# Moving the channel projections of layer 0 from the opening stage into the decode turns of a hybrid decoder kernel

### Which function is being tuned?

```python
z = h @ w_in_a[j]                       # 1024 -> 2560
q, k, v, xr, gr = jnp.split(z, SPLIT_A, axis=-1)
if is_sample:                           # 8 requests, 4096 past keys each
    k_past = cache_k[j, page_table].reshape(nb, -1, N_ATT_HEADS, 2, ATT_HD)
    v_past = cache_v[j, page_table].reshape(nb, -1, N_ATT_HEADS, 2 * ATT_HD)
    o = diff_attn_sample(q, k, v, k_past, v_past, rel_bias, lam)
else:                                   # 4 heads x 4 blocks of 128 queries
    o = diff_attn_prompt(q, k, v, rel_bias, lam)
xc, rbuf = causal_dwconv(xr, buf0, rg_conv_w[j], rg_conv_b[j])
hr, h_last = rglru(xc, h0, ...)
rg = hr * jax.nn.gelu(gr)
mix = jnp.concatenate([o.reshape(nb, t, ATT_WIDTH), rg], axis=-1) @ w_out_a[j]
```

### Which lines change?

The two channel blocks become 16 units, one in each tick of a list in turns 0 and 1 (8 matmul groups of one bank each per turn). The query and key transposes become 8 units in ticks 28 to 35. The first prompt block moves from tick 7 to tick 37, and the 16 blocks lie 5.25 ticks apart up to tick 116. EARLY falls from 72 to 48, 26 key pieces are placed in the first 32 ticks, and the remaining 54 in the next 80.

```diff
-EARLY = (DEC + 1) // 2 * NG + NG // 2
+EARLY = 3 * NG
...
 def keys_by(tick):
 
-    return min(DEC * NG, EARLY + -(-(DEC * NG - EARLY) * (tick + 1) // (TICKS - NG)))
+    first = min(tick + 1, 2 * NG)
+    return min(DEC * NG, EARLY + -(-26 * first // (2 * NG)) +
+               -(-(DEC * NG - EARLY - 26) * (tick + 1 - first) // (TICKS - 3 * NG)))
...
+CHANNEL_TICKS = [0, 1, 3, 4, 5, 7, 8, 10, 12, 14, 16, 18, 20, 22, 25, 27]
+SPREAD_TICKS = [28 + i for i in range(2 * TILES)]
+LOGIT_TICKS = [37 + (21 * n + n // 15) // 4 for n in range(HEADS * TILES)]
...
+            if now in CHANNEL_TICKS:
+                order.append(("channels", CHANNEL_TICKS.index(now)))
+            if now in SPREAD_TICKS:
+                order.append(("queries_keys", SPREAD_TICKS.index(now)))
...
-            n = 2 * turn
-            if turn < DEC:
-                if n == 0 and tick == 7:
-                    order.append(("logits", 0))
-                if tick in (8, 12) and n + tick // 4 - 1 < HEADS * TILES:
-                    order.append(("logits", n + tick // 4 - 1))
-                if tick in (9, 13):
-                    order.append(("weights", n + (tick == 13)))
-                if tick in (10, 14):
-                    order.append(("outputs", n + (tick == 14)))
+            for what, behind in (("logits", 0), ("weights", 2), ("outputs", 3)):
+                if now - behind in LOGIT_TICKS:
+                    order.append((what, LOGIT_TICKS.index(now - behind)))
...
-            if turn >= 1 and tick == (1 if turn == DEC else 5) and n % TILES == 0:
-                order.append(("headnorm", n // TILES - 1))
+            for h in range(HEADS):
+                if now == LOGIT_TICKS[TILES * h + TILES - 1] + 6:
+                    order.append(("headnorm", h))
...
-        for _ in range(2):
-            tlayout(abank, act_bank_full, na)
-
         pe.wait_ge(consts, 16 * 7)
-        pe.wait_ge(act_bank_free, na[0])
-        for t in range(TILES):
-            for part in range(2):
-                b = abank()
-                for h in range(HEADS):
-                    m = pe.transpose(b[:, h * P:(h + 1) * P], z[:, t, part * AW + h * P:part * AW + (h + 1) * P],
-                                     ident[:, :])
-                m.then_inc(act_bank_full, 1)
...
+        held = {}
+
+        def channels(u):
+
+            c, half = divmod(u % (2 * RB), 2)
+            if u % (2 * RB) == 0:
+                held[0] = wblock()
+            b = abank()
+            for k in range(KD):
+                m = pe.matmul(b[:, 0:HALF], held[0][:, k, c * P:(c + 1) * P], hT[:, k, half * HALF:(half + 1) * HALF],
+                              start=(k == 0), stop=(k == KD - 1))
+            m.then_inc(act_bank_full, 1)
+            if u % (2 * RB) == 2 * RB - 1:
+                pe.wait_ge(act_bank_full, na[0])
+                pe.sem_inc(weights_used, 1)
+
+        def queries_keys(u):
+            t, part = divmod(u, 2)
+            b = abank()
+            for h in range(HEADS):
+                m = pe.transpose(b[:, h * P:(h + 1) * P], z[:, t, part * AW + h * P:part * AW + (h + 1) * P], ident[:, :])
+            m.then_inc(act_bank_full, 1)
...
+            if n == 0:
+                pe.wait_ge(act_bank_free, A_QK)
```

More of the change, by code:

```diff
@@ L506, in program @@
     A_K = 2 * (TILES + 1) + 2 + DEC + TILES + 2 + 3
-    A_QB = 2 * (TILES + 1) + 3 * (TILES + 2) + 2 * 2 * RB + 2 * TILES + DEC + 1 + 2 * HEADS
+    A_QB = 2 * (TILES + 1) + 3 * (TILES + 2) + DEC + 1 + 2 * HEADS
+    A_QK = A_QB + 2 * 2 * RB + 2 * TILES
     A_PEER = 2 * (TILES + 1) + PH + 1 + HC // 4 * (2 * TILES - 1) + DT + 2 + AHEAD
-    A_CG = A_QB + 2 * HEADS * TILES + 4 * RB + A_PEER + 2 * (TILES + 1) + 2 * KD
+    A_CG = A_QK + 2 * HEADS * TILES + 4 * RB + A_PEER + 2 * (TILES + 1) + 2 * KD
     A_BG = A_CG + 2 * KD
@@ L947, in _ @@
         mine = dict(maximum=maximum, spread=spread, values=values, logits=logits, outputs=outputs, headnorm=headnorm,
-                    gates=gates, totals=totals, turned=turned)
+                    gates=gates, totals=totals, turned=turned, channels=channels, queries_keys=queries_keys)
         for what, k in attention_order():
@@ L1258, in _, with channels, queries_keys @@
                 head_bias(2 * j)
-        for j in range(2):
-            if j == 1:
[L1262 to L1282, removed]
+        def channels(u):
+            j, c = divmod(u // 2, RB)
+            b = take()
+            if u == 2 * RB:
+                act.wait_ge(stored, 16 * HEADS)
+            if j == 1:
+                act.copy(grT[:, c, u % 2 * HALF:(u % 2 + 1) * HALF], b[:, 0:HALF]).then_inc(act_bank_free, 1)
+            elif u % 2 == 0:
+                act.copy(xp[:, c, RGC - 1:RGC - 1 + HALF], b[:, 0:HALF]).then_inc(act_bank_free, 1)
+            else:
+                step(act.copy(xp[:, c, RGC - 1 + HALF:RGC - 1 + SEQ], b[:, 0:SEQ - HALF]))
+                act.copy(xd[:, c, :, RGC - 1], b[:, SEQ - HALF:HALF]).then_inc(act_bank_free, 1)
+        def queries_keys(u):
+            t, part = divmod(u, 2)
+            b = take()
+            dst = (qT if part == 0 else kT)[:, :, cols(t)]
+            src = b[:, :].rearrange("p (h c) -> p h c", h=HEADS)
+            act.mul(dst, src, HD ** -0.5 if part == 0 else 1.0).then_inc(act_bank_free, 1)
         b = take()
@@ L1354, in _ @@
         mine = dict(subtract=subtract, keep=keep, logits=logits, outputs=outputs, headnorm=headnorm, gelu=gelu,
-                    gates=gates, decays=decays)
+                    gates=gates, decays=decays, channels=channels, queries_keys=queries_keys)
         for what, k in attention_order():
@@ L1744, in conv @@
             if c == 0:
+                dve.wait_ge(act_bank_free, A_QK)
                 dve.wait_ge(outputs_stored, 16 * 4)
```

### What did one profiled run look like?

One profiled execution on the slowest core, in us unless ns is written; L12 is line 12 of the kernel. 1 busy time (PEld: TensorE's weight loads), 2 busy tenths in 40 slices (PEclk: granted clock), 3 DMA queues, 4 the chain that ended last, 5 costly groups with the idle time before them and its releaser, 6 DMA issues.

```text
span 3443.5 us, 58272 instructions
## 1 busy us (share of the span) xinstructions
PE 3035.7 (88%) x18074; PEld 2023.3 (59%) x18074; DVE 2647.2 (77%) x5849; ACT 414.7 (12%) x992; POOL 1632.3 (47%) x1448
## 2 busy tenths in 40 slices
PE   7976677998777999999998998998778999999997
PEld 3542223887534666666655884887534666666554
DVE  7987763578999888888777033578999888888777
ACT  2112230212100000000000100112100000000000
POOL 4766740010177666677664000010177666667564
PEclk9975668999898999999999999999899999999998
DMA  7889975132399999999999228132499999999998
GB/s 265 300 302 330 323 268 163 51 117 98 125 400 393 406 410 410 404 410 410 409 410 359 78 74 141 56 117 98 146 409 403 409 409 410 393 409 410 409 410 328
DMA packets 299986, 1021.71 MB, mean 297 GB/s; under 512 B 57806, under 2 KB 59254, under 8 KB 296639
## 3 DMA queue, kind: packets, MB, share of 16 engines
q0 software_dynamic: 188928, 687.95, 51.7%
q1 hardware_dynamic: 79792, 323.58, 24.3%
q10 hardware_dynamic: 31118, 8.21, 2.5%
HBM read 1013.91 MB, written 5.72 MB: 296 GB/s over the span
## 4 chain that ended last, share of the span: by engine, by line
PE 41%; DMA 22%; DVE 15%; issue 14%; POOL 5%; ACT 1%; DVEq 1%; POOLq 0%; ACTq 0%
DMA hn<-peer_v_in,area 9%; PE ps L809 7%; PE ps L1100 6%; PE ps L1091 5%; PE ps L972 5%; DMA area<-peer_u_in,area 4%; PE ps L1023 4%; DMA hn<-peer_u_in,area 4%; PE ps L797 3%; DMA area<-peer_v_in,area 3%; PE ps L766 2%; DVE area L2054 2%; PE ps L984 2%; POOL area L654 2%; PE ps L1011 2%
## 5 line engine op out<-in xcount | busy, mean ns | idle before, releaser
L654 POOL DMA_INDIRECT area<-peer_u_in,area x396 | 489.5, 1236 | 878.0 <-DVE area L2054 409.6
L1100 PE MATMUL ps<-area 128*128 128x512 f32 x1600 | 742.8, 607 | 34.1 <-DVE area L2042 33.6
L1091 PE MATMUL ps<-hT,area 128*128 128x256 f32 x3200 | 723.3, 379 | 0.0
L1091 PEld LDWEIGHTS ps<-hT,area 128*128 128x128 f32 x3200 | 608.0, 190 | 168.0 <-issue 95.7
L654 POOL DMA_INDIRECT area<-peer_v_in,area x396 | 455.2, 1150 | 363.8 <-DVE xs L2059 155.5
L1100 PEld LDWEIGHTS ps<-area 128*128 128x128 f32 x1600 | 295.1, 193 | 339.8 <-issue 337.8
L2054 DVE CUSTOM_DVE_ANT_0 area<-area,hn 128x1024 f32<-128x1024 f32 x384 | 455.9, 1224 | 33.4 <-DMA area<-peer_u_in,area 26.3
L1011 PEld LDWEIGHTS ps<-area 128*128 128x128 bf16 x6144 | 186.0, 97 | 191.0 <-issue 165.8
L1011 PE MATMUL ps<-area 128*128 128x32 bf16 x6144 | 193.0, 177 | 116.6 <-DVE area L1945 114.7
L2059 DVE SCALAR_TENSOR_TENSOR hn<-area,hn 128x1024 f32<-128x1024 f32 x192 | 246.0, 1281 | 48.1 <-DMA area<-peer_v_in,area 46.4
L2059 DVE SCALAR_TENSOR_TENSOR xs<-area,xs 128x1024 f32<-128x1024 f32 x192 | 246.2, 1283 | 40.0 <-DMA area<-peer_v_in,area 26.1
(11 more groups left out here) (286 smaller groups left out, 3533.1 us busy)
## 6 DMA issues: line engine op xcount, KB each, us to landing
area<-peer_v_in SPq DMA_DIRECT2D x256, 512.0 KB
area<-peer_ut_in SPq DMA_DIRECT2D x200, 512.0 KB, 8.6
area<-wq_in SPq DMA_DIRECT2D x8, 2048.0 KB, 18.7
hn<-peer_ut_in SPq DMA_DIRECT2D x28, 512.0 KB, 3.5
gain<-peer_ut_in SPq DMA_DIRECT2D x28, 512.0 KB, 3.4
area<-w_in_c_in SPq DMA_DIRECT2D x6, 2048.0 KB, 8.1
area<-w_in_a_in SPq DMA_DIRECT2D x5, 2048.0 KB, 12.1
area<-peer_u_in,area POOLq DMA_INDIRECT x396
```

The costliest lines, as they stand in the source:

```text
L654: pool.indirect_dma_start(ring[r], None, ins[what + str(l)], bass.IndirectOffsetOnAxis(ap=idx[:, i:i + 1], axis=0)).then_inc(rows_landed[r ...
L1091: m = pe.matmul(ps[c % 2][:, 0:DT * P], us[c][:, k, :], hT[:, k, 0:DT * P], start=(k == 0), stop=(k == KD - 1))
L1100: m = pe.matmul(ps[2 + 2 * t + h][:, :], cT[:, c % 2, t * P:(t + 1) * P], vs[c % 2][:, h * 512:(h + 1) * 512], start=False, stop=False, sk ...
```

### What were the times without the change?

| | before |
|---|---|
| median of 3 runs (lowest, highest) | 3450.61 us (3439.51, 3456.7) |
| profiled execution, its time | 3445.26 us |
| profiled execution, its span | 3443.5 us |
| PE busy | 3035.7 us (88%) |
| DVE busy | 2647.2 us (77%) |
| GpSimd busy | 1632.3 us (47%) |
| DMA | 1021.71 MB, mean 297 GB/s |

### What was expected?

The prediction took DMA to bound the turns: 109 MB gave 19 us gained at about 341 GB/s, or 47 us at 373 GB/s. It expected about 24 us less, 3427 us, with a range of 3403 to 3450 us.

### Faster or slower?

Change in run time: +1.3%.

The changed kernel took 3492.5 us (median of 4 runs, 3487.54 to 3495.05), against 3449.95 us for the kernel before in the same comparison. The ratio is 1.0133, with a 95% interval of 1.0117 to 1.0149: about 43 us slower, where 24 us less was forecast.

A forecast was written before the change was run, and what follows sets the result against it.

The forecast's parts named there:

- The opening becomes about 57 us shorter: Before the turns: DVE's 48 early key pieces end near 148 us, so the turns begin about 57 us earlier.
- The turns gather 109 MB at 341 GB/s, so the last value piece is done at 475 us: Turns: near 109 MB at 341 GB/s need 320 us; last value piece near 475 instead of 494 us, 19 us gained.
- The mark of 494 us for the kernel before: End of the turns: when the prediction had the last value piece done in the kernel before the change.
- the 24 us of the forecast: Whole kernel: the expected gain, beside 19 us at about 341 GB/s and 47 us at 373 GB/s throughout.
- DVE has about 39 us of work a turn, as much as DMA needs, so the turns keep pace: Turns 2 to 6: 10.8 key pieces and 2.7 prompt blocks give DVE about 39 us a turn, as DMA needs.
- 24 key pieces, 58 us of DVE work and 12.6 MB, go into the turns for what DMA needs to bring them: Turns: 24 key pieces at 2.43 us, 58 us of DVE work, add about 12.6 MB, counted at DMA's rate.
- PE has room for the 57 us of channel work in turns 0 and 1, and its clock stays up: Turns 0 and 1: PE's gaps, about a third, take the 57 us; denser work should keep its clock up.
- The slower way that was named: Turns 0 and 1: PE stays at clock 0.54, values and gathers wait, about 3470 us; slower by over 0.5%: chance 0.11.

### Why was the prediction wrong?

The change moved the two channel projections of layer 0 and 24 of the early key pieces from the opening stage into the decode turns, and packed the 16 prompt attention blocks into turns 2 to 7. The prediction gave 3427 us. The kernel took 3492.5 us instead of 3449.95 us.

**Main cause.** The turns stretched by 101.0 us (from 257.3 to 358.3 us between the starts of turns 0 and 7), while the shorter opening saved 56.1 us. Runs that add the parts one after another show where the 101.0 us come from. The prompt blocks in their new places alone lengthen the turns by 42.3 us, the channel work added to that by 21.7 us, and the 24 key pieces added last by 37.0 us. Only with the last of these did the opening get shorter. In kernel time the blocks alone cost 47 us (3490.71 against 3443.3 us). Everything else of the change on top of them gained nothing that can be told from noise: 1.0133 of the kernel before with the whole change (1.0117 to 1.0149), 1.0143 with the blocks alone (1.0117 to 1.0169). Without the blocks in either kernel, the rest of the change made the kernel 14.9 us slower (3429.13 against 3414.27 us). So the moved key pieces and channel work eat up what the shorter opening saves, and the net loss is the new placement of the prompt blocks. The shares depend on what else is moved: the key pieces alone, moved first, cost the turns 61.0 us.

**The opening becomes about 57 us shorter: right.** Turn 0 began at 153.5 us instead of 209.6 us. It took both moves: with the channel work moved but the keys as before it began at 208.1 us, with the keys alone moved at 209.7 us.

**The turns gather 109 MB at 341 GB/s, so the last value piece is done at 475 us: this is the step that failed.** It took DMA as what sets the turns and its rate as a constant. Turns that begin 57 us earlier and end 19 us earlier are 38 us longer; they became 101.0 us longer. From turn 0 to turn 7 the rate was 330 GB/s before and 277 GB/s after. By an estimate from these rates, the larger amount accounts for 43 us and the lower rate for 58 us. The gathers came later because their slots came free later: from 150 to 520 us GpSimd waited 91.0 us for slots before and 134.6 us after, of these 41.2 and 96.8 us for value slots that PE frees. The last value piece ran at 572 us. The mark of 494 us for the kernel before was misread too: its last value piece ran at 526 us. And the 24 us of the forecast are no result of this step, which gives 19 us, or 47 us at the highest rate; they were chosen in between.

**DVE has about 39 us of work a turn, as much as DMA needs, so the turns keep pace: failed in the same way.** The prompt blocks entered only here, as DVE work, and their new places were put at nothing; those places alone cost 47 us. (Turns 2 to 6 hold three blocks each, not 2.7.) The sum itself was right, but it was taken for a length: in turns 2 to 5 DVE was busy 152 of 203 us, 38 us a turn, and the turns took 51 us in the mean. PE waited 114 us for DVE (43 us before): 61.3 us for the maxima at the heads of turns and 52.5 us for softmax weights of prompt blocks. The Trainium skill, page "Trainium Architecture — The Big Picture", section "Inside one NeuronCore", says that each engine has its own instruction stream and that the streams meet only through semaphores. The traces agree: an engine that is busy three quarters of the time still set the pace, since what stood behind each wait in its stream stood still as well.

**24 key pieces, 58 us of DVE work and 12.6 MB, go into the turns for what DMA needs to bring them: too cheap when they are moved alone.** At the 341 GB/s of the forecast 12.6 MB are 37 us. With only the key schedule changed, the turns took 61.0 us more, at 306 instead of 330 GB/s. In the changed kernel, whose turns were already longer by the blocks and the channel work, the same pieces took 37.0 us more. So they cost DMA's price in one kernel and more than DVE's in the other.

**PE has room for the 57 us of channel work in turns 0 and 1, and its clock stays up: half right.** The clock did stay up: the granted clock was 0.89 and 0.83 of 2.4 GHz in turns 0 and 1 (0.57 there before), and the channel work took 61.5 us. The page "TensorE: Matmul & The Clock Gate" of the Trainium skill, Part 1, names two levels, 1.2 and 2.4 GHz; the stretches of 0.50 in the kernel without blocks, where PE was busy about half of the time, and of 1.00 in the projections are these two. But there was no room. Turns 0 and 1 together took 65.1 us before; gaps of a third are 22 us of that, against 57 us of work, and the rest had to come from the clock. With the blocks in their new places and the keys as before, adding the channel work lengthened turns 0 and 1 from 62.8 to 84.2 us, and PE was busy 79.0 of these 84.2 us. In the changed kernel PE was busy 79.6 of 104 us there, and its order added waits. Seven of the units ran back to back ahead of the first value piece. GpSimd waited 8.27 us for a value slot, and DVE then 7.85 us for a key page. The Trainium skill, page "DMA: Bandwidth & Descriptors", section "Anatomy of one DMA", states that a wait happens on the issuing sequencer ahead of dispatch, never in the DMA engines. By it a gather whose own slot is free stands still behind one whose slot isn't, and the trace agrees: the key gather behind the 8.27 us ran 0.30 us after the value gather had ended, with no wait of its own.

**The slower way that was named,** PE stuck at a clock of 0.54 with values behind the channel blocks and gathers behind the values, at 3470 us, had the right chain for turns 0 and 1 and the wrong ground: the waits came at a granted clock of 0.83 to 0.89. It had no part for the prompt blocks, which cost the most.

**What stays open.** Why the blocks cost so much at their new places is shown only in part. The waits between PE and DVE became longer, not more: at the heads of turns from 23.9 to 42.2 us and for weights from 19.1 to 41.7 us with the blocks alone moved. With weights and outputs one and two ticks behind the logits, in place of two and three, the new places cost 29 us instead of 47 us. But four things came together in every run with moved blocks: three blocks a turn instead of two, their steps beside the decode request's softmax steps, weights and outputs only one to three ticks behind the logits instead of 5 to 14, and the moved head norms. Three blocks a turn with the old distance, or two a turn with the new one, would take them apart and were not tried. Nor is it known why the same 24 key pieces cost the turns 61.0 us alone and 37.0 us in the changed kernel. Giving value gathers a later place in GpSimd's order left the time at 3494.7 us. It shortened turns 0 and 1 by 10.3 us and lengthened the turns behind them by 18.5 us, and the wait for PE's slots (96.8 to 7.8 us) came back as one for DVE's (37.8 to 117.8 us). A deeper ring of key pages was not tried.

### What carries over to other kernels?

Idle time in a stretch of engines that wait for each other is not room: before work is moved there, ask for each wait which instruction ends it, and what in that engine's order will now stand ahead of it. Moving many short steps that pass between two engines is a change of its own and wants a price of its own: the same 16 blocks cost 29 to 47 us more at new ticks, three a turn and with less time between the steps of each, with no work added. When work leaves an opening stage, count everything that must leave with it: here 24 of DVE's key pieces overlapped the projections at no cost (taking them out alone left the opening at 209.7 us), and cutting the projections forced them into the turns.

### What did the runs show of the hardware?

The granted clock and the time went opposite ways: turns 2 to 6 of the changed kernel had 0.57 to 0.65 and took 45 to 58 us; those of the kernel before without blocks had 0.50 to 0.53 and took 32 to 37 us. The two kernels do not hold the same work, so this shows only that a higher granted clock is no sign of a shorter turn. The gathers reached 365 to 368 GB/s at a DMA share of 0.98 to 0.99 over 100 us in the kernel without blocks. With the blocks at their old places single stretches of 40 us had 372 to 373 GB/s at 0.98 to 0.99, but the turns as a whole ran at 330 GB/s, and those of the changed kernel at 277 GB/s.
